# mLSTM weight rows stacked in one tile and turned into columns by one matmul a chunk, with the first chunk's scores half a tile later

### What does this kernel compute?

```python
z = jnp.matmul(h, w_in).astype(f32)
...
def step(carry, xs):
    C, n, m = carry
    qc, kc, vc, ic, fc = xs
    b = jnp.cumsum(fc, -1)
    dlog = jnp.where(causal, b[..., :, None] - b[..., None, :] + ic[..., None, :], -jnp.inf)
    inter = b + m[..., None]
    m_t = jnp.maximum(inter, jnp.max(dlog, -1))
    w = jnp.exp(dlog - m_t[..., None])
    s_inter = jnp.exp(inter - m_t)
    qk = jnp.einsum('bhtd,bhsd->bhts', qc, kc) * w
    num = s_inter[..., None] * jnp.einsum('bhvd,bhtd->bhtv', C, qc) + jnp.einsum('bhts,bhsv->bhtv', qk, vc)
    den = s_inter * jnp.einsum('bhd,bhtd->bht', n, qc) + jnp.sum(qk, -1)
    h = num / jnp.maximum(jnp.abs(den), jnp.exp(-m_t))[..., None]
    m_new = m_t[..., -1]
    wl = jnp.exp(b[..., -1:] - b + ic - m_new[..., None])
    dec = jnp.exp(b[..., -1] + m - m_new)
    C_new = dec[..., None, None] * C + jnp.einsum('bhs,bhsv,bhsd->bhvd', wl, vc, kc)
```

### What was edited?

The four rows go to one 128-partition tile, `stack`, at partitions 0, 32, 64 and 96, which is set to zero at the start of the program. ScalarE's exponentials write there directly, and one more copy on ScalarE brings the input gate's row. One matmul a chunk, with 100 rows of `stack` as weights and 16 columns picked out of the identity, gives all four columns of that chunk: 5 matmuls instead of 20. The scores of chunk 0 are issued behind the half `u = 0` instead of ahead of it.

```diff
+        stack = rows[:, 6, :]
...
             def mlstm_columns():
                 pe.wait_ge(S("consts_in"), 16)
-                pe.wait_ge(S("ml_exps"), 5)
+                pe.wait_ge(S("ml_exps"), 6)
                 for h in range(MH):
                     mm(bank(4)[:, 12 * h:12 * h + 12], sel[:, h, :], r_dec[:, 0:12])
-                for k, r in enumerate((r_w, r_s, r_e, r_i)):
-                    for c in range(NCH + 1):
-                        n = L if c < NCH else NSAMP
-                        e = 48 + 20 * k + 4 * c
-                        last = mm(bank(4)[0:n, e:e + 4], r[:, L * c:L * c + n], ident[0:4, 0:4])
+                picks = ident[0:100, :].rearrange("p (k e) -> p k e", k=4)[:, :, 0:4]
+                for c in range(NCH + 1):
+                    n = L if c < NCH else NSAMP
+                    out = bank(4)[0:n, 48:128].rearrange("p (k e) -> p k e", k=4)[:, :, 4 * c:4 * c + 4]
+                    last = mm(out, stack[0:100, L * c:L * c + n], picks)
                 last.then_inc(S("ml_bcast"), 1)
...
-                    if u % 8 == 0:
+                    if u == 1 or c and u % 8 == 0:
                         ml_scores(c)
...
-            for r in (r_s, r_w, r_dec[:, 0:12]):
-                A(r, r, ACT.Exp).then_inc(S("ml_exps"), 1)
-            A(r_e, r_m, ACT.Exp, scale=-1.0).then_inc(S("ml_exps"), 1)
+            for to, r in ((stack[32:36, :], r_s), (r_w, r_w), (r_dec[:, 0:12], r_dec[:, 0:12])):
+                A(to, r, ACT.Exp).then_inc(S("ml_exps"), 1)
+            A(stack[64:68, :], r_m, ACT.Exp, scale=-1.0).then_inc(S("ml_exps"), 1)
+            A(stack[96:100, :], r_i, ACT.Copy).then_inc(S("ml_exps"), 1)
...
-                dve.wait_ge(S("ml_exps"), 9)
+                dve.wait_ge(S("ml_exps"), 10)
...
+            V.memset(stack, 0.0)
             V.memset(keep[:, 0, 0:1], 0.0).then_inc(FREE[0], 1)
```

### What does the profiler show before the change?

How to read it: one execution, slowest core, us unless ns; L and a number is a source line. 1 busy time by engine, 2 the same in 40 slices (tenths; PEclk the granted TensorE clock), 3 DMA queues, 4 the chain that set the end, 5 groups by cost and what they waited for, 6 DMA issues and landing times.

```text
span 1702.1 us, 35492 instructions
## 1 busy us (share of the span) xinstructions
PE 1634.4 (96%) x14994; PEld 1571.9 (92%) x14994; DVE 1051.2 (62%) x1539; ACT 490.0 (29%) x717; POOL 857.9 (50%) x721
## 2 busy tenths in 40 slices
PE   7999999889999999999999999999999999999997
PEld 6999987778988999999999999977899999999996
DVE  4935876757566677776623249876677777764012
ACT  5003325401152433333310041222324333333001
POOL 4745576478016544444467657400564444444663
PEclk9989998999999999999999999988999999999999
DMA  5211220210261222222222222274222222222232
GB/s 195 75 62 63 75 108 1 76 52 38 50 235 62 95 77 84 86 75 85 85 79 79 80 74 85 94 210 124 88 95 75 86 77 84 86 75 79 80 90 87
DMA packets 50686, 149.21 MB, mean 88 GB/s; under 512 B 17552, under 2 KB 19232, under 8 KB 48416
## 3 DMA queue, kind: packets, MB, share of 16 engines
q1 hardware_dynamic: 50592, 147.91, 27.1%
HBM read 127.58 MB, written 19.13 MB: 86 GB/s over the span
## 4 chain that ended last, share of the span: by engine, by line
PE 65%; POOL 5%; DVE 5%; issue 3%; DMA 1%; ACT 1%; SPq 1%; ACTq 0%; DVEq 0%; POOLq 0%
PE PP L280 64%; DVE arena L267 2%; POOL dual L267 2%; POOL rowbuf L267 1%; POOL dual_r L267 1%; DMA w_ring<-in_w 1%; SPq L545 1%; DVE rstd L267 1%; DVE hT_r L270 0%; DMA y_scratch<-arena 0%; DVE hT L270 0%; PE PP L1755 0%; DVE arena L1029 0%; DVE arena L1028 0%; DVE arena L270 0%
## 5 line engine op out<-in xcount | busy, mean ns | idle before, releaser
L280 PE MATMUL PP<-arena_r,dual_r 128*128 128x288 f32 (+1 forms) x6428 | 1112.5, 297 | 18.0 <-POOL arena_r L267 8.1
L280 PEld LDWEIGHTS PP<-arena_r,dual_r 128*128 128x128 f32 (+1 forms) x6428 | 959.3, 188 | 23.2 <-issue 12.0
L280 PE MATMUL PP<-hT_r,dual_r 128*128 128x288 f32 (+1 forms) x2176 | 644.9, 296 | 0.0
L267 POOL TENSOR_TENSOR dual_r<-w_ring,dual_r 128x1024 fp32r<-128x1024 f32 (+1 forms) x198 | 484.7, 2448 | 43.3 <-ACT dual_r L2041 23.8
L280 PEld LDWEIGHTS PP<-hT_r,dual_r 128*128 128x128 f32 (+1 forms) x2176 | 408.7, 188 | 1.2
L267 POOL TENSOR_TENSOR dual_r<-w_ring,cst 128x1024 fp32r<-128x1024 f32 (+1 forms) x104 | 195.9, 1884 | 399.9 <-PE PP L280 257.1
L270 DVE SCALAR_TENSOR_TENSOR rowbuf<-rowbuf,convp 128x592 f32<-128x592 f32 x176 | 269.2, 1530 | 91.3 <-ACT rowbuf L2067 90.7
L280 PE MATMUL PP<-arena 64*64 64x64 f32 (+9 forms) x3608 | 197.3, 252 | 20.7 <-issue 5.4
L280 PEld LDWEIGHTS PP<-arena 64*64 64x64 f32 (+3 forms) x3608 | 173.9, 144 | 40.5 <-issue 20.3
L2041 ACT ACTIVATE dual_r<-w_ring 128x1024 fp32r<-128x1024 f32 (+1 forms) x92 | 97.3, 1058 | 343.1 <-PE PP L280 343.1
L267 DVE TENSOR_TENSOR xT<-PP,xT 128x576 f32<-128x576 f32 x32 | 24.2, 758 | 245.6 <-PE PP L280 245.6
(11 more groups left out here) (293 smaller groups left out, 1398.0 us busy)
## 6 DMA issues: line engine op xcount, KB each, us to landing
w_ring<-in_w SPq DMA_DIRECT2D x150, 512.0 KB, 3.4
w_ring<-in_w_down SPq DMA_DIRECT2D x32, 448.0 KB, 3.3
w_ring<-in_w_down SPq DMA_DIRECT2D x16, 512.0 KB, 3.5
xT<-in_x SPq DMA_DIRECT2D x8, 576.0 KB, 7.6
gy_scratch<-dual SPq DMA_DIRECT2D x1, 2304.0 KB, 9.0
dual<-gy_scratch SPq DMA_DIRECT2D x1, 2304.0 KB, 13.8
out_y<-hT SPq DMA_DIRECT2D x4, 576.0 KB
xT<-in_C SPq DMA_DIRECT2D x1, 2064.0 KB, 7.5
```

The source lines that it names most:

```text
L267: return eng.tensor_tensor(out, a, b, op)
L280: return nc.tensor.matmul(out, lhsT, rhs, start=start, stop=stop)
```

### How fast was the old version?

| | before |
|---|---|
| median of 3 runs | 1701.29 us (1700.7 to 1703.49) |
| the profiled execution | 1703.88 us, span 1702.1 us |
| mean granted TensorE clock | 0.977 |
| TensorE matmul (PE) busy | 1634.4 us (96%), 14994 records |
| TensorE weight load (PEld) busy | 1571.9 us (92%) |
| VectorE (DVE) busy | 1051.2 us (62%) |
| GpSimd (POOL) busy | 857.9 us (50%) |
| ScalarE (ACT) busy | 490.0 us (29%) |
| chain that ended last, by engine | PE 65%, POOL 5%, DVE 5%, issue 3% |

### What was expected?

The prediction took TensorE to bound the kernel around the columns; 4.8 us of columns and wait, 1.95 us of scores and some 1.9 us of half tile made about 8.7 us saved, giving 1692.7 us, range 1690.0 to 1697.3 us.

### Faster or slower?

Faster: a run takes 0.57% less time than it did.

| | before | after |
|---|---|---|
| median | 1702.25 us (7 runs, 1700.7 to 1706.96) | 1691.26 us (7 runs, 1689.04 to 1696.6) |
| ratio, 95% interval | | 0.9943 (0.9927 to 0.9959) |
| the profiled execution | 1703.88 us, span 1702.1 us | 1693.67 us, span 1691.9 us |
| mean granted clock | 0.977 | 0.979 |
| TensorE (PE) busy, records | 1634.4 us, 14994 | 1625.4 us, 14964 |

The ratio compares the two groups of runs: the kernel became faster by 0.57%, which is 9.7 us of 1702.25 (7.0 to 12.4 us). The two medians differ by 11.0 us, inside that interval. The 30 records fewer on TensorE are the two times 15 matmuls that left.

What follows compares the result with a forecast made beforehand.

Steps and rivals of the forecast that it cites:

- The first step of the prediction: Around the columns of the projection, TensorE bounds the kernel, so what it saves there moves everything behind it forward.
- columns, and TensorE's wait for their copies: Before chunk 0's scores: 10 records replace 40 and the wait hides behind a half tile, saving 4.8 us or a little more.
- chunk 0's scores at the full clock: Behind the columns: chunk 0's scores take a later chunk's 2.06 us instead of 4.0 us, saving 1.95 us.
- The third term: Half tile behind chunk 0's scores: no longer run at half the clock, 109.88 to about 113.8 us, saving some 1.9 us.
- The step the sum stood on: At the small matmuls: if the low stretch becomes too short to lower the clock, all three terms are saved, about 8.7 us.
- The named way to the other side: Sparse matmuls still lower the clock, under full half tiles: about 1696.5 us; if later stages also absorb the rest, 1701 us.
- the second and third term: Behind the columns: full clock for chunk 0's scores, 1.95 us, and for the half tile behind them, some 1.9 us.
- What was said to lie off the path: One 576-column memset on VectorE at the start and one 4-row ScalarE copy, long before the columns; chunk 0's weights still in time.

### Why was the prediction right?

The forecast was 1692.7 us, in a range of 1690.0 to 1697.3; measured were 1691.26 us. The main cause is that TensorE passes the stage of the columns 8.44 us sooner: from the first matmul of that stage to chunk 0's transposes ("the stretch") it took 22.44 us at a mean granted clock of 0.77 before, and 14.00 us at 1.00 after. Of this, 4.8 us are the columns' own time and TensorE's wait for their copies, and 3.6 us are the full clock, which the scores and half tiles behind them now have. The 8.44 us are all of the gain that the edit was shown to cause, and repeated profiles gave 22.43 and 13.99 us.

The first step of the prediction, that TensorE bounds the kernel there, so that what it saves moves everything behind it forward, held: 1580.8 us lay behind the stretch before and 1580.7 after (1581.8 and 1579.5 in the second profiles).

The three terms of its sum, as forecast and as measured between the two profiles:

| term | forecast | measured |
|---|---|---|
| columns, and TensorE's wait for their copies: 6.11 to 1.22 us, less 0.06 us more for the decays | 4.8 us | 4.8 us |
| chunk 0's scores at the full clock: 4.01 to 2.06 us | 1.95 us | 1.95 us |
| half tiles behind them at the full clock: 11.40 to 9.74 us for three | 1.9 us | 1.66 us |
| sum | 8.7 us | 8.44 us |

The third term was put a little high because it took half the clock for twice the time: in the trace before, the half tile's matmuls start 0.24 us apart at the low clock and 0.13 us apart at the full one.

The step the sum stood on was the condition that the low stretch becomes too short to lower the clock. It held, but no row ahead of the result showed how short is short enough; that was a judgment, and the runs show how close it was. With only the scores moved (20 small matmuls kept) the clock fell, and the stretch lost 2.04 us; with only the rows stacked (scores still ahead of the half tile) TensorE waited 1.34 us for the copies, the clock fell during that wait, and the stretch lost 2.66 us. Together that is 4.7 us, and the change itself won 8.44: the other 3.7 us, part clock and part wait, came only with both. The reverse shows it too: with each of the 5 new column matmuls issued four times, nothing else changed, the clock fell again, the stretch grew back by 4.53 us, and the kernel was timed 3.5 us slower than after.

This is the account of the stretch. The whole time does not part the variants so well: with only the scores moved the kernel was timed 8.7 us under the kernel before (4.1 to 13.3), which is not told apart from the change's 9.7, and with only the rows stacked 5.4 us. In their profiles some 4 to 7 us of the gain lie far behind the stretch, where the clock fell for less time than in the kernel before or after; why is open. The forecast of the total has nothing of this, and needed nothing, since that part came out alike before and after.

The named way to the other side, that the sparse matmuls still lower the clock, did not come about in after. Its price was the second and third term together, 3.85 us, which gave 1696.5 us. No run had just this, but the price looks too high: with a half tile in front, the scores stood behind the low stretch and took 2.07 us in both kernels that lost the clock this way, and the half tile paid 1.5 and 1.95 us. That the kernel with the column matmuls fourfold took 1695.66 us is near 1696.5 by chance, since 3.0 us of its loss in the stretch are the added matmuls.

What was said to lie off the path did: the memset ran at 0.94 us, ScalarE's copy at 66.49 us, 30 us before the columns, and chunk 0's weights were ready 3.6 us before they were needed.

The measured 9.7 us (7.0 to 12.4) exceed the 8.44 us, which lie inside the interval. In the first pair of profiles 1.64 us of the difference lay ahead of the changed code, where the kernel before ran part of the time at a low clock; a second profile of the unchanged kernel did not. So the excess is not shown to be the edit's.

### What carries over to other kernels?

Between dense matmuls, count a run of tiny ones as a length of time, and look at the granted clock during it and behind it: where it fell here, the half tiles behind the run paid 1.5 to 2.4 us. Shorten such a run and put dense work, not a wait, directly behind it; do both before judging either, since in the stretch that was changed one of the two alone won 2.0 or 2.7 us and both 8.4. Read such a gain from the stretch itself and profile it twice: the rest of this kernel moved by up to 7 us between variants whose code there is the same. Before spreading small matmuls among dense ones of another kind, time one pair: here that cost 0.48 us each, more than twice what they cost in a row.

### What did the runs show of the hardware?

TensorE's clock fell from its full level (2.4 GHz) to half (1.2 GHz) while its records left no gap: with 20 matmuls of 4 rows by 4 columns in a row it fell 4.7 us behind the first small matmul in both profiles of the kernel before, and 4.1 us behind it where only the scores were moved; with 20 of 100 rows by 16 columns, 5.2 us behind it. With 2.3 us of small matmuls and then a wait it fell 3.0 us behind the first, 0.7 us into the wait. With 2.2 us of them and dense work directly behind, it did not fall in two profiles. The Trainium skill, TensorE: Matmul & The Clock Gate, section "HAM oscillation", gives idle gaps between groups of matmuls as what lowers the clock; the runs with 20 small matmuls show it without an idle gap, and the measurement decides.

A matmul with 100 rows of weights cost no more than one with 4: at the full clock the records of both start 0.11 us apart where the weights have 128 columns. The same page of the Trainium skill, section "Step-by-step: what each phase is for", says that loading weights takes time by their columns and that the number of rows does not matter; the trace agrees: in a row of records whose weights have 100 rows, they start 0.06 us apart with 64 columns and 0.11 us apart with 128.

A small float32 matmul between the projection's matmuls, whose operands are of the rounded float32 type, cost 0.48 us on average over 24 of them, and the matmuls around it started later than in a dense row: 0.22 us from the dense one to the small one, 0.32 us from the small one to the next dense one, and 0.23 us to the one behind that, where two dense ones follow each other in 0.13 us. Which property of the operands causes it was not tried.
